# A weight ring of nine slots in place of ten, with the experts' pairs in loops on TensorE and SyncE

**Profile.** How to read it: one execution, slowest core, us unless ns; L and a number is a source line. 1 busy time by engine, 2 the same in 40 slices (tenths; PEclk the granted TensorE clock), 3 DMA queues, 4 the chain that set the end, 5 groups by cost and what they waited for, 6 DMA issues and landing times.

```text
span 840.7 us, 9656 instructions
## 1 busy us (share of the span) xinstructions
PE 764.5 (91%) x3765; PEld 366.0 (44%) x3765; DVE 235.3 (28%) x545; ACT 150.9 (18%) x389; POOL 63.4 (8%) x126
## 2 busy tenths in 40 slices
PE   4799688999999999896899999999999999996794
PEld 1345445536444444342334564455644434442331
DVE  0002544455201101000057228375510101010056
ACT  0201223213111110110122132232311101110120
POOL 0000001000200010101000110000200001101000
PEclk9599799999999999999999999999999999999998
DMA  8999980249999999999999999753199999999971
GB/s 307 389 308 401 389 307 1 101 180 415 403 416 417 422 418 415 423 415 416 419 404 374 387 329 422 308 208 114 71 396 415 423 417 416 420 417 417 419 310 51
DMA packets 78530, 287.46 MB, mean 342 GB/s; under 512 B 6508, under 2 KB 12140, under 8 KB 62100
## 3 DMA queue, kind: packets, MB, share of 16 engines
q1 hardware_dynamic: 74452, 275.60, 82.9%
q10 hardware_dynamic: 2880, 7.03, 2.1%
q0 software_dynamic: 1152, 4.19, 1.2%
HBM read 278.99 MB, written 7.82 MB: 341 GB/s over the span
## 4 chain that ended last, share of the span: by engine, by line
PE 54%; SPq 26%; DVE 8%; DMA 8%; ACT 3%; issue 2%; POOL 0%; DVEq 0%; ACTq 0%
SPq L596 13%; PE bank L1083 12%; SPq L591 7%; PE bank L1117 6%; DMA ring<-in_exp_w_up 5%; PE bank L924 5%; PE bank L785 5%; PE bank L765 4%; SPq L592 4%; PE bank L1054 3%; PE bank L688 3%; PE bank L667 3%; PE bank L870 2%; DMA ring<-in_w_mod 2%; PE bank L716 2%
## 5 line engine op out<-in xcount | busy, mean ns | idle before, releaser
L1083 PE MATMUL bank<-ring,arena 128*64 128x512 f32 x1024 | 228.4, 600 | 23.2 <-DMA ring<-in_exp_w_up 22.4
L1083 PEld LDWEIGHTS bank<-ring,arena 128*64 128x64 f32 x1024 | 75.2, 139 | 172.8 <-issue 154.1
L1117 PE MATMUL bank<-ring,arena 128*64 128x512 f32 x512 | 113.8, 596 | 4.5 <-DMA ring<-in_exp_w_down 3.5
L1657 DVE TENSOR_TENSOR arena<-bank,arena 128x256 f32<-128x256 f32 x32 | 13.6, 424 | 243.5 <-ACT arena L1826 243.5
L1117 PEld LDWEIGHTS bank<-ring,arena 128*64 128x64 f32 x512 | 36.2, 137 | 70.3 <-issue 63.2
L1054 PE MATMUL bank<-arena 128*128 128x128 f32 x512 | 62.2, 275 | 0.0
L1054 PEld LDWEIGHTS bank<-arena 128*128 128x128 f32 x512 | 59.6, 192 | 1.3 <-issue 1.0
L1736 ACT ACTIVATE arena<-bank 128x512 f32<-128x512 f32 (+6 forms) x67 | 37.1, 579 | 108.5 <-PE bank L785 34.0
L1826 ACT ACTIVATE arena<-bank 128x256 f32<-128x256 f32 x32 | 12.3, 383 | 231.6 <-PE bank L1083 231.6
L688 PE MATMUL bank<-ring,cwin 128*32 128x512 f32 x256 | 34.7, 694 | 10.5 <-DMA ring<-in_w_mod 10.5
L1984 POOL TENSOR_SCALAR arena<-const,cur 128x64 f32<-128x64 f32 x64 | 27.3, 442 | 217.8 <-PE bank L1062 209.4
(11 more groups left out here) (178 smaller groups left out, 683.5 us busy)
## 6 DMA issues: line engine op xcount, KB each, us to landing
ring<-in_exp_w_gate SPq DMA_DIRECT2D x64, 1024.0 KB, 20.0
ring<-in_exp_w_up SPq DMA_DIRECT2D x64, 1024.0 KB, 20.0
ring<-in_exp_w_down SPq DMA_DIRECT2D x64, 1024.0 KB, 24.0
ring<-in_w_mod SPq DMA_DIRECT2D x24, 2048.0 KB, 19.0
expert_rows<-arena ACTq DMA_DIRECT2D x12, 512.0 KB, 8.0
ring<-in_w_out_ab SPq DMA_DIRECT2D x2, 2048.0 KB, 19.2
ring<-in_w_in_c SPq DMA_DIRECT2D x2, 2048.0 KB, 23.4
ring<-in_w_out_c SPq DMA_DIRECT2D x2, 2048.0 KB, 12.0
```

Source lines behind the costliest of these rows:

```text
L1083: mm = nc.tensor.matmul(pb(key)[SLOTS * hf:SLOTS * (hf + 1), :], xeT[b][:, k * P + SLOTS * a:k * P + SLOTS * (a + 1)], w[:, :, k % 4, hf * ...
L1117: mm = nc.tensor.matmul(pb(key)[SLOTS * a:SLOTS * (a + 1), :], hp[:, c:c + SLOTS], w[:, a, kf % 2, hf * HALF:(hf + 1) * HALF], start=(kf = ...
```

**Timings so far.**

- median of 3 runs: 842.48 us (842.09 to 843.49)
- profiled execution: 842.48 us, span 840.7 us
- PE busy: 764.5 us, 91%
- DVE / ACT / POOL busy: 235.3 / 150.9 / 63.4 us
- moved by DMA: 287.46 MB, 342 GB/s over the span
- L1083, gate and up matmuls: 228.4 us busy, 1024 of them
- L1117, down matmuls: 113.8 us busy, 512 of them

**Reference program.**

```python
def moe(h, router_w, router_bias, w_gate, w_up, w_down):
    ...   # gates: for each token, top-1 group of experts, top-2 experts in it
    hid = jax.nn.silu(jnp.einsum("nd,edf->nef", x, w_gate)) * jnp.einsum("nd,edf->nef", x, w_up)
    y = jnp.einsum("nef,efd->nd", hid * gates[:, :, None].astype(hid.dtype), w_down)
    return y.reshape(b, t, d)
...
for l in range(DEPTH):          # DEPTH = 2
    # adaLN modulation from w_mod, attention (layer 0: latent + windowed, layer 1: GQA), LayerNorm
    # modulation, moe, LayerNorm
```

**Change tried.** The ring gets nine slots. With nine, the slots repeat after 18 blocks, three pairs, so TensorE runs pairs 1 to 6 and SyncE loads pairs 0 to 5 in loops of two passes over three pairs (the semaphore counts they wait for come from the loop's register, through the parameter `i` that was there). The DMA scratch goes from 2048 bytes to the default. The two output tiles of layer 0's attention (`oT_even`) go from the ring's block of small weights to the arena, which grows from 9728 to 10176 columns; `hid`, `t_sb` and `hp` shift by 256 columns; and `mhalf`, the exponents of GpSimd's inverse root, has 40 columns and is read at the columns of its operand.

```diff
-RING = 10
+RING = 9
...
-        mhalf = sb("mhalf", 20)
+        mhalf = sb("mhalf", 40)
...
-        arena = sb("arena", 9728)
+        arena = sb("arena", 10176)
...
+        oT_even = [ar(o0 + 3200 + 256 * b, 256) for b in range(2)]
...
-        e_sb, hid, t_sb = (ar(8192 + 256 * i, 256) for i in range(3))
-        hp = ar(8960, 768)
+        e_sb, hid, t_sb = (ar(8192 + 256 * i, 256) for i in (0, 2, 3))
+        hp = ar(9216, 768)
...
-        oT_even = [block_ap(lora_n)[:, 3584 + 256 * b:3840 + 256 * b] for b in range(2)]
...
             def load_experts(l):
-                for j in range(N_PAIR):
+                with sp.Fori(0, 2) as i:
+                    for j in range(3):
+                        load_pair(l, j, i)
+                for j in range(6, N_PAIR):
                     load_pair(l, j)
...
                 pair(l, 0)
-                for j in range(1, N_PAIR - 1):
-                    pair(l, j)
+                with pe.Fori(0, 2) as i:
+                    for j in range(1, 4):
+                        pair(l, j, i)
                 last_pair(l)
...
-                Q.tensor_tensor(rstd[:, c0:c1], ss[:, c0:c1], mhalf[:, 0:c1 - c0], ALU.pow).then_inc(s_rstd, 1)
+                Q.tensor_tensor(rstd[:, c0:c1], ss[:, c0:c1], mhalf[:, c0:c1], ALU.pow).then_inc(s_rstd, 1)
...
-    nc = _bacc.Bacc("TRN2", target_bir_lowering=False, num_devices=1, dynamic_dma_scratch_size=2048)
+    nc = _bacc.Bacc("TRN2", target_bir_lowering=False, num_devices=1)
```

**Effect.** Change in run time: +1.3%.

| | before | after |
|---|---|---|
| median | 842.99 us (842.09 to 846.32, 4 runs) | 855.11 us (850.87 to 856.44, 4 runs) |
| ratio after to before | | 1.0126, 95% interval 1.0093 to 1.0158 |
| span of the profiled execution | 840.7 us | 852.3 us |

The changed kernel is slower by 1.26%, some 10.6 us of 843 (7.8 to 13.3 by the interval). The ratio is an estimate of its own; the quotient of the two medians, 1.0144, lies inside its interval. First lines of the page of the changed kernel: span, engines' busy time, the costliest groups (busy, mean ns of one, idle time of the engine before them and what ended it).

A forecast was written before the change was run, and what follows sets the result against it. The prediction took the weight stream to bound the experts' stages, each starting with one block less in stock: 842.5 us plus 2 x 5.03 = 10.1 us gave 852.6 us, with a range of 849 to 856.5 us.

The forecast's parts named there:

- Layer 1's term: Layer 1's experts' stage: one block less in stock, so the stream delivers every block one block time later, 5.03 us.
- Layer 0's term: Layer 0's experts' stage: one block less in stock, so the stream delivers every block one block time later, 5.03 us.
- the DMA to be no busier afterwards than before: After attention in both layers: releases that start further loads come at the same moments, so all 5.03 us a stage stays.
- The loops: TensorE and SyncE, back edge between pairs 3 and 4: little cost; stalls at entry or last pair may add 1-2 us.
- The rival: Each experts' stage's end: smaller program and larger scratch relieve stream or gather by about 5 us, leaving 842 us; faster 0.03.
- the DMA share of 0.40: Before layer 1's experts' stage: DMA nearly still because every slot is full, so one slot less leaves one block less.

**Why the prediction was right, and which of its terms was too small.**

**Main cause.** The smaller ring leaves one block of weights less in SBUF when each layer's experts begin, and those stages are bound by the weight stream, so each ends about a block time later. In the profiles layer 0's stage took 6.6 us longer and layer 1's 5.0, of the 11.6 us by which the whole span grew (852.3 for 840.7). Shown three ways: setting ten slots to nine in the kernel before, and nothing else, gave 1.0125 times its time (1.0095 to 1.0156), where the whole change gave 1.0126 (1.0093 to 1.0158); holding one load back during each attention, with all ten slots kept, gave 1.0142 (1.0092 to 1.0192); and in all of these layer 1's stage ran 128 to 129 us before its first wait for a load, against 150 us with ten blocks in stock and 108 with eight slots.

**Layer 1's term: 5.03 us expected, 5.0 measured.** The prediction divided a block of 2.10 MB by the 417 GB/s of the full queues. From its first gate matmul to its last wait for a load the stage took 196.5 us for 191.5, and each kernel that began it with one block less was within 0.1 us of that. The rate is that of one core with its DMA engines full, 416 to 419 GB/s in the experts' stretches. The Trainium skill, "DMA: Bandwidth & Descriptors", section "Bandwidth", has 425 GB/s for 16 MB in one transfer with the pair's other core idle, and a ceiling of 435; the trace agrees to about 2%.

**Layer 0's term was too small: 5.03 us expected, 6.6 measured.** From the modulation matmuls whose releases restart the loads to its last wait for a load, layer 0 took 246.2 us for 239.5. In the three other kernels that began with one block less it took 5.9 to 7.1 us longer than before, by one profile each. The prediction took every block to cost one block time of 5.03 us. It also took the DMA to be no busier afterwards than before, and nothing to absorb the loss; that step missed too, in the other direction.

With nine slots, the block that is pushed back out of attention to the moment when loads resume, at 178 us, is the last block of `w_mod`, whose rows are 512 floats long, runs of 2 KB where the expert blocks have runs of 8 KB. Such blocks move more slowly: from 110 to 120 us of the kernel before, where `w_mod` alone was loaded, the queues moved 386 GB/s with the DMA engines full, which makes 5.4 us a block. Whether the short runs or their spacing in DRAM slow it was not tried.

```profile
DMA packets 1909, 3.86 MB, mean 386 GB/s; under 512 B 32, under 2 KB 32, under 8 KB 1908
```

Between 178 and 200 us the queues show the block, first before, then after the change:

```profile
DMA packets 1148, 8.39 MB, mean 381 GB/s; under 512 B 120, under 2 KB 120, under 8 KB 130
```

```profile
DMA packets 1806, 7.76 MB, mean 353 GB/s; under 512 B 92, under 2 KB 92, under 8 KB 1116
...
ring<-in_w_mod SPq DMA_DIRECT2D x1, 2048.0 KB, 10.6
```

In these 22 us the changed kernel moved 8.39 - 7.76 = 0.63 MB less, 1.5 us at 417 GB/s, and 0.3 us of that is a later start of the modulation matmuls (177.56 for 177.30). But most of it comes back. Before the change the queues ran short at 210 us: nearly all that SyncE had issued up to 195 was in, and it issued the next load at 209.6. After the change the extra block still kept them busy. The same 6 us, before and after, with DMA share and GB/s at the end of the row:

```profile
207.00:213.00 6.00, 6.00 (x59) 2.29 (x62) 3.33 (x7) 0.00 (x0) 3.62 (x10) 1.00 0.96 347
```

```profile
207.00:213.00 6.00, 6.00 (x60) 1.83 (x56) 3.23 (x7) 0.00 (x0) 3.96 (x11) 1.00 1.02 406
```

The bytes moved from the start of these modulation matmuls, over the first 42 us and then up to the end of the last wait, before and after:

```profile
DMA packets 2698, 15.98 MB, mean 380 GB/s; under 512 B 238, under 2 KB 238, under 8 KB 1262
...
DMA packets 17813, 98.53 MB, mean 411 GB/s; under 512 B 1572, under 2 KB 1572, under 8 KB 10020
```

```profile
DMA packets 3429, 15.85 MB, mean 377 GB/s; under 512 B 216, under 2 KB 216, under 8 KB 2264
...
DMA packets 18939, 101.23 MB, mean 411 GB/s; under 512 B 1597, under 2 KB 1597, under 8 KB 11069
```

After 42 us the changed kernel lags by 0.13 MB, 0.3 us, and over the whole stretch the rate is 411 GB/s in both. So the slower block is not what made the term 6.6. By the last wait the changed kernel had moved 101.23 - 98.53 = 2.70 MB more. The block is 2.10 of that; the other 0.60 MB, 1.4 us at 417 GB/s, must be loads queued behind the awaited one, which had come further when it landed, as the other queues moved the same to 0.05 MB. With the block's 5.03 us and the 0.3 us that is 6.7 of the 6.6. In the three other kernels the same excess was 0.20 to 0.65 MB. Why it differs from kernel to kernel was not tried and stays open.

**The loops cost nothing that these runs resolve, as forecast.** With nine slots and the pairs written out again the kernel took 852.1 us, 1.0138 times before (1.0103 to 1.0173), no less than with the loops; a cost of less than some 3 us would not stand out in these intervals. In the trace the step from pair 3 to pair 4 of layer 1, where the loop jumps back, cannot be told from a written-out one: from the first down matmul to the next pair's first gate matmul it is 710.52 - 703.60 = 6.92 us, and 679.08 - 672.16 = 6.92 us in the kernel before, at a step that also waits for nothing.

```profile
703.60 7.09 PE L1120 MATMUL bank<-ring,arena 128*64 128x512 f32 x32
710.52 13.90 PE L1086 MATMUL bank<-ring,arena 128*64 128x512 f32 x64
```

```profile
672.16 7.09 PE L1117 MATMUL bank<-ring,arena 128*64 128x512 f32 x32
679.08 13.90 PE L1083 MATMUL bank<-ring,arena 128*64 128x512 f32 x64
```

The Trainium skill, "Advanced Engine Details and Errata", section "Control Flow Timing", puts a branch at about 51 ns and a compare-and-branch at about 108 ns; a cost of that size is not visible in this step.

**The rival did not show.** It was that the smaller program and the larger DMA scratch would relieve the stream at each stage's end. The stream moved 417 and 419 GB/s in the stretches of 360 to 420 and 740 to 780 us, for 417 and 416 before. The larger scratch came out as no gain: with nine slots and written-out pairs the ratio was 1.0138 with it and the moved tiles, 1.0125 without.

**What was left out.** The prediction looked at the two experts' stages alone, and it read the DMA share of 0.40 between 580 and 620 us as a queue that stands nearly still; that share is a mean of one block loaded from 586 to 592, nothing up to 609, and the stage's own full stream after it. Between the stages, layer 1's first output projection, which waited for nothing in the profile before, waits 0.59 us after the change, 1.51 with nine slots as the only edit and 1.95 with the whole change but its pairs written out. The `w_out_c` loads are issued at 506.60 us for 496.26, 10.3 us later, while the projection comes 7.6 us later. It is small with nine slots and 6.39 us with eight.

**What to carry to other kernels.**

Where a stage is bound by a weight stream and starts on stock laid in while the queues would idle, a prefetch slot is worth one block time per such stage, whatever the stage's own rates look like: find the stretch before it in which the DMA share falls because all slots are full, and multiply. Take that as a size to within some 2 us: here the two stages lost 5.0 and 6.6 us for a block time of 5.03. Then check whether the queue ran short after the loads resumed, since the pushed-out block fills part of such a gap, and look for the next stage whose load landed with only a few microseconds to spare. The time from a stage's start to its first wait for a load is a sharper gauge of stock than the kernel's time, which varied by several microseconds between runs here.

**What the runs showed that was not expected.**

- The price of slots is not linear: from ten to nine it was 10.6 us (ratio 1.0126), from ten to eight 29.7 us (1.0353). The second slot brought a new wait of 6.39 us for layer 1's output weights, and the eight matmuls behind it took 6.06 us for 3.70, as the granted clock was 0.50, that is 1.2 GHz, from 529 to 533 us, after that idle time.
- Blocks of `w_mod`, in runs of 2 KB, moved at 386 GB/s from 110 to 120 us of the kernel before, and expert blocks, in runs of 8 KB, at 416 to 419, with the DMA engines full in both. Yet pushing one such block back to where loads resume cost little beyond its size: 0.63 MB less had been moved between 178 and 200 us, but only 0.13 MB less 42 us after the modulation matmuls' start.
- The profiled executions differed by up to 4 us ahead of the first experts' stage, and not by the number of slots: the modulation matmuls that restart the loads began at 177.3 us in the kernel before, at 173.5 with one load held back and at 177.6 in the changed kernel. So a span of 847.1 us (one load held back in each attention) and one of 854.8 (nine slots alone) hide experts' stages that agree within 1.2 us each: 2.8 us of the 7.7 lie ahead of the first stage and 3.7 between the two, of which 1.51 are the wait for the output weights.
